# Five staging buffers for gate blocks, and the queries loaded head by head around the keys

## The chip, the cores and the metric

The kernel runs on all 8 cores of one Trainium2 chip. The metric is the device time in microseconds of the slowest core, one launch for the whole input. TensorE (PE) multiplies, VectorE (DVE), ScalarE (ACT) and GpSimd (POOL) do the elementwise work, and SyncE (SP) issues nearly all DMA transfers.

## What is computed

One decoder layer on x of 2048 tokens by 1024 features, float32:

```
h = rms_norm(x, norm_pre);  proj = h @ w_in
y_a = gdn_branch(...)          # gated delta rule, 4 heads of 128
y_b = diff_attn_branch(...)    # softmax(q1 k1) - lam * softmax(q2 k2), ALiBi, 4 heads
y_c = short_conv_branch(...)   # b * conv3(c * x_in)
branch_out = einsum('blkw,kwd->blkd', stack(y_a, y_b, y_c), w_branch)
gates  = sigmoid(merge_logits.reshape(bsz, seq, 3, 1024))     # merge_logits: last 3072 columns of proj
merged = sum(gates * branch_out, axis=2)
x = x + rms_norm(merged @ w_out, norm_post)
```

## The kernel before, in words

Each core owns 256 of the 2048 tokens (OWN = 256). It computes keys and values for all tokens ("full" blocks), but everything that belongs to its own tokens (the queries, the branch gates, the merge logits) only for these 256. Such a piece is an **own block**: 128 output features by 256 tokens, 24 matmuls (`own_part`, L1054: 8 feature tiles times three products of high and low halves). There are 56 of them in the list `OWNS` (L69). The last 24, numbers 32 to 55, are the **gate blocks**. This text numbers them 0 to 23, so gate block n is own block 32 + n.

**The path of an own block o.** SP loads its 512 KB of weights (`load_own`, L599), which it does once block o - 4 has been multiplied. ACT makes the high half (`own_high`, L1354), POOL the low half (`own_low`, L845), PE multiplies, and DVE scales the product out of PSUM (`take_own`, L1961). PE has two PSUM banks for this work up to own block 43, so it starts block o only when DVE has taken block o - 2 (L1061). A gate block isn't needed before the merge at the end, so DVE writes it into a **staging buffer** `gate_st[n % 2]`, and SP stores that to the DRAM tensor `gates` (`store_own`, L615). DVE may overwrite a buffer only when its store has landed:

```
need(dve, gate_out[n % 2], 16 * (n // 2))
scaled(gate_st[n % 2][:, :])
```

**Around the change.** The kernel goes through 17 steps of the delta rule (`for c in range(TILES + 1)`), with own blocks filled in between, and then through 8 attention items j = 0 to 7, two of 128 tokens for each head. Every engine runs its own program in a fixed order, so an instruction that waits holds back all that stands behind it on that engine.

- Step c = 15 computes gate blocks 1 and 2, step 16 gate blocks 3 to 6, and the lead-in of attention (j = -1) gate blocks 7 and 8. Item j = 0 has gate block 9, item j = 1 has 10 and 11, and so on.
- SP, at the end of c = 15, loads the queries `q_in` (two transfers, one for each half of the partitions) and the keys of head 0 `k_in` (two transfers, L629). Then, in step 16, it alternates the store of gate block n - 1 with the weights of block n + 4: first the store of 2, then the weights of 7, and so on up to the weights of 10. After `delta_over` (L542), which waits for both of DVE's `out_norm`, it loads the values of head 0 `v_in` (L633) and the keys of head 1, then the store of 6 and the weights of 11.
- DVE, in step 16: takes gate blocks 3 and 4, `out_norm(0)`, takes 5, `out_norm(1)`, takes 6, multiplies `y_c`. Then `biased(0, 0)` adds the ALiBi table to the scores of item 0, it takes 7, `biased(0, 1)`, takes 8, `invert(0)`, `biased(1, 0)`, `combine(0)` (the subtraction of the two maps, L2114), takes 9.
- ACT, in step 16: `out_square(1)`, `own_high` for gate block 7, `out_scale(1)` (which `out_norm(1)` needs), `own_high` for 8. In attention: `own_high` of 9 and 10, `exps(0, 0)`, half of the values, `exps(0, 1)`, the other half. Item 0: `own_high` of gate block 11, `exps(1, 0)`, `take_probs(0)`, `exps(1, 1)`.
- PE, at the end of step 16 and into attention: gate block 4, `out_product(1)`, 5, `out_squares(1)`, 6; then `scores(0, 0)` for three key groups (waits for `q_ld` and `k_ld`), gate block 7, the rest of item 0's scores, `turn_values(0)` (transposes, waits for `v_in`), gate block 8, the other half of them, `scores(1, 0)`, gate block 9, more scores, `turn_probs(0)`.

The queries in `q_in` take 1024 KB for each half of the partitions. The merge at the end reads the gates back (`load_gates`, L778). In rows, the helpers `tt` (L1735), `stt` (L1738), `f` (L1332) and POOL's `tt` (L835) stand for many operations, which are told apart by their tiles. L1201 is a score matmul, L1213 a transposition of values, L954 to L956 the three products of an own block.

Of the kernel before, what the change touches and what calls it, by code (L numbers as in the profile page):

```python
# [28 lines left out]
P = 128  # L29
# [18 lines left out]
MAPS = 2  # L48
# [140 lines left out]
def build(nc, x_pieces, x_own, consts_in, vecs_in, w_full, w_ab_in, w_own, alibi_in, a_log, dt_bias, lam_vecs,  # L189
          norm_post, w_branch, w_out, out):  # L190
    with ExitStack() as ctx:
        def sem(name):
            return ctx.enter_context(nc.semaphore(name))
# [12 lines left out]
        class Room:  # L206
# [5 lines left out]
            def __call__(self, name, shape, dt=F32):  # L212
# [11 lines left out]
        ident, ones, triu, mask_lo, mask_up, pair32 = [consts[:, n, :] for n in range(6)]  # L224
        vec = keep("vec", [P, VECS])
        diff_w = keep("diff_w", [P, 1])
        lam_in = keep("lam_in", [P, 4, QK_DIM])
        lam_s = keep("lam_s", [P, 4])
        neg_lam = keep("neg_lam", [P, 1])
        head_in = keep("head_in", [P, 2, H])  # L230
        tab = {n: keep("tab_" + n, [P, TILES * H]) for n in
               ("g", "cum", "ncum", "tot", "e_last", "k_decay", "lnb", "cumlnb", "ss", "lnss")}
        ab_cols = keep("ab_cols", [P, TILES, 4 * H])
        ab_sum = keep("ab_sum", [P, TILES, 2 * H])
        ab_exp = keep("ab_exp", [P, TILES, 2 * H])
        log_coef = keep("log_coef", [P, TILES, 2 * H])
        coef = keep("coef", [P, TILES, 2 * H])
        neg_coef = ab_exp[:, :, 0:H]
        cum_rows_sb = keep("cum_rows_sb", [TILES * H, P])
        w_ab = keep("w_ab", [P, KT, 4 * H], F32R)  # L240
        w_ab_raw = keep("w_ab_raw", [P, KT, 2 * H])
# [174 lines left out]
        def dram(name, shape):  # L416
# [27 lines left out]
        ow_ld, ow_hi, ow_lo, own_mm, own_evac = sems("ow_ld", 4), sem("ow_hi"), sem("ow_lo"), sem("own_mm"), sem("own_evac")  # L444

        first_x_ld = {0: ow_ld[1], 1: ow_ld[2], 2: x_ld[0], 4: ow_ld[3], 6: x_ld[1]}
        qa_done, qa_st, gate_out = sem("qa_done"), sems("qa_st", 2), sems("gate_out", 2)
        q_conv, silu_done = sem("q_conv"), sem("silu_done")

        C = {n: sem("c_" + n) for n in (  # L450
# [11 lines left out]

        A = {n: sem("a_" + n) for n in ("score", "biased", "top", "exp", "mix", "scaled", "probs", "turn",
                                        "turned", "pv", "sq", "rs", "on", "y",
                                        "alibi", "alibi_ld", "q_ld", "v_ld")}
        k_ld = sems("k_ld", 2)

        M = {n: sem("m_" + n) for n in ("wo_hi", "wo_lo", "y_hi", "y_lo", "wb_hi", "wb_lo", "mm",
# [89 lines left out]
        def _(sp):  # L558
# [56 lines left out]
            def store_own(o):  # L615
                if o < 0:
                    return
                kind, n, _ = OWNS[o]
                if kind == "qa":
                    sp.wait_ge(qa_done, n + 1)  # L620
                    sp.dma_start(q_parts[n], qa_hi[n % 2][:, :, :].bitcast(F32)
                                 ).then_inc(qa_st[n % 2], 16)
                elif kind == "gate":
                    sp.wait_ge(own_evac, o + 1)
                    sp.dma_start(gates[n // 3, n % 3], gate_st[n % 2][:, :]).then_inc(gate_out[n % 2], 16)

            def load_keys(h):
                for part in range(2):
# [115 lines left out]
            for c in range(TILES + 1):  # L744
                for o in CHUNK_OWNS[c]:
                    store_own(o - 1)
                    load_own(o + 4)
                if c + 2 < TILES:
                    load_chunk(c + 2)
                if c == TILES - 1:  # L750

                    early_over(sp)
                    all_stored(sp)
                    for half in range(2):
                        sp.dma_start(q_in[half * QK_DIM:(half + 1) * QK_DIM, :, :, :, :].rearrange("c h m t r -> c (h m) (t r)"),
                                     q_parts.rearrange("h (m c) t r -> c (h m) (t r)", m=MAPS)).then_inc(A["q_ld"], 16)
                    load_keys(0)
                if c == Q_ROWS:
                    sp.dma_start(alibi[:, :, :], alibi_in).then_inc(A["alibi_ld"], 16)
            delta_over(sp)  # L760
# [16 lines left out]

            def load_gates(d):  # L778
                need(sp, M["sum"], d - GATE_SLOTS + 1)
                for n in range(2):  # L780
                    sp.wait_ge(gate_out[n], 16 * len(range(n, 3 * (d + 1), 2)))
                sp.dma_start(gate_in[d % GATE_SLOTS][:, :, :], gates[d].rearrange("b p r -> p b r")
                             ).then_inc(gate_ld[d % GATE_SLOTS][0], 16)

# [166 lines left out]
        def _(pe):  # L951
# [240 lines left out]
            def scores(j, m, groups):  # L1192
                h, t = j // OWN_TILES, j % OWN_TILES
                if t == 0 and m == 0 and groups[0] == 0:
                    pe.wait_ge(k_ld[h % 2], 32 * (h // 2 + 1))
                for g in groups:
                    n = scores_before(j) + m * item_groups(j) + g
                    w = min(R, item_blocks(j) * P - g * R)
                    need(pe, A["biased"], n - SCORE_BANKS + 1)
                    for part in range(2):  # L1200
                        last = pe.matmul(bank[n % SCORE_BANKS][:, 0:w],  # L1201
                                         q_in[:, h, m, part, t * P:(t + 1) * P].bitcast(F32R),
                                         k_in[h % 2][:, m, g * R:g * R + w].bitcast(F32R),
                                         start=(part == 0), stop=(part == 1))
                    last.then_inc(A["score"], 1)
# [527 lines left out]
        def _(dve):  # L1733
# [227 lines left out]
            def take_own(o):  # L1961
# [32 lines left out]
                    dve.wait_ge(own_evac, o + 1)  # L1994
                    then(tt(y_own[:, 2 * H + n, :], sc_y[:, :], sc_x[:, 0:OWN], ALU.mult))
                elif kind == "gate":
                    need(dve, gate_out[n % 2], 16 * (n // 2))
                    scaled(gate_st[n % 2][:, :])
                else:
                    if kind == "zb" and n == 0:  # L2000
                        all_stored(dve)
# [266 lines left out]
```

## Time and profile before

| | us |
|---|---|
| median of 3 runs | 894.3 (890.42 to 894.75) |
| the profiled execution, its own time | 896.7 |
| its span on the slowest core (7) | 894.9 |
| spans of the 8 cores | 877.4 to 894.9 |
| PE busy, share of the span | 829.0 (93%) |
| DVE busy | 505.1 (56%) |
| ACT busy | 355.5 (40%) |
| POOL busy | 380.7 (43%) |

The page of the profile gives the busy time of each engine and, in its fourth part, the chain of work that ended last: on each link, the instruction or transfer that released the next. PE has 72% of that chain and DMA 14%; `DMA gates<-gate_st` alone has 4%. An engine's idle time matters only where it lies on this chain. A single transfer can appear with its issue and the time to its landing.

### The profile page before, as it was taken

The page shows a single profiled execution, that of the slowest core. Times are in us where ns is not written, and L with a number is a line of the kernel's source. Part 1 is how long each engine was busy: PE and PEld are TensorE (multiplying, and loading weights), DVE is VectorE, ACT ScalarE, POOL GpSimd, SP SyncE. Part 2 cuts the span into 40 slices and gives each one's busy share as a digit, 9 for nine tenths or more (in the row PEclk, how much of TensorE's full clock was granted, in tenths as well). Part 3 has the DMA queues.
Part 4 walks back from the last instruction along what each step waited for, and adds up shares of the span by engine and source line. Part 5 has one row for each costly group of instructions (what it writes and reads, how often), then busy time and mean ns, then how long its engine had stood idle before and what let it go on. Part 6 is the DMA issues. An engine that isn't in the chain of part 4 may idle for free.

```text
span 894.9 us, 13718 instructions; the slowest of 8 cores (877.4 to 894.9 us)
## 1 busy us (share of the span) xinstructions
PE 829.0 (93%) x5193; PEld 722.8 (81%) x5193; DVE 505.1 (56%) x936; ACT 355.5 (40%) x676; POOL 380.7 (43%) x226
## 2 busy tenths in 40 slices
PE   4999999999988999989999999999957899999887
PEld 3677888888866877878899999999957789989775
DVE  4893958665122279497823354645305665654992
ACT  5761222112555544201232433235324555656641
POOL 3781211110432443012367766667525466534750
PEclk9999999999999999999999999999987999999999
DMA  7421211133799887533797677667597566817931
GB/s 200 156 95 47 118 71 71 71 89 101 188 200 192 242 219 208 142 129 129 182 237 198 171 210 196 198 155 224 155 221 216 168 130 179 222 37 246 317 138 48
DMA packets 113874, 145.72 MB, mean 163 GB/s; under 512 B 32208, under 2 KB 80528, under 8 KB 110352
## 3 DMA queue, kind: packets, MB, share of 16 engines
q1 hardware_dynamic: 105088, 121.73, 49.8%
q10 hardware_dynamic: 8720, 23.11, 8.5%
q8 instruction: 42, 0.69, 0.3%
q14 instruction: 24, 0.20, 0.1%
HBM read 108.08 MB, written 36.73 MB: 162 GB/s over the span
## 4 chain that ended last, share of the span: by engine, by line
PE 72%; DMA 14%; DVE 6%; SPq 3%; issue 2%; ACT 2%; POOL 1%; DVEq 0%; ACTq 0%
PE bank L954 17%; PE bank L956 16%; PE bank L955 16%; PE bank L960 10%; DMA kT<-kv_saved 5%; DMA gates<-gate_st 4%; PE bank L1236 2%; PE bank L1201 2%; PE bank L1222 2%; PE bank L994 2%; DVE s_buf L1738 1%; PE bank L1156 1%; DMA stage<-x_pieces 1%; PE bank L1180 1%; DMA wb_raw<-w_branch 1%
## 5 line engine op out<-in xcount | busy, mean ns | idle before, releaser
L835 POOL TENSOR_TENSOR w_r<-w_slot,w_r 128x1024 fp32r<-128x1024 f32 x68 | 175.5, 2581 | 223.7 <-ACT w_r L1332 220.9
L954 PE MATMUL bank<-xT_hi,w_r 128*128 128x512 f32 x512 | 206.2, 403 | 15.1 <-DVE xT_lo L1738 9.7
L955 PE MATMUL bank<-xT_lo,w_r 128*128 128x512 f32 x512 | 201.5, 394 | 0.0
L956 PE MATMUL bank<-xT_hi,w_r 128*128 128x512 f32 x512 | 201.5, 393 | 0.0
L954 PE MATMUL bank<-xo_hi,w_r 128*128 128x256 f32 (+1 forms) x448 | 133.0, 297 | 12.4 <-DVE gate_st L1735 11.0
L1332 ACT ACTIVATE w_r<-w_slot 128x1024 fp32r<-128x1024 f32 (+1 forms) x74 | 74.7, 1030 | 167.1 <-DMA w_slot<-w_full 78.1
L954 PEld LDWEIGHTS bank<-xT_hi,w_r 128*128 128x128 f32 x512 | 97.7, 191 | 38.7 <-DVE xT_lo L1738 11.6
L955 PE MATMUL bank<-xo_lo,w_r 128*128 128x256 f32 (+1 forms) x448 | 128.3, 286 | 0.0
L956 PE MATMUL bank<-xo_hi,w_r 128*128 128x256 f32 (+1 forms) x448 | 127.9, 286 | 0.0
L956 PEld LDWEIGHTS bank<-xT_hi,w_r 128*128 128x128 f32 x512 | 97.4, 190 | 21.0
L955 PEld LDWEIGHTS bank<-xT_lo,w_r 128*128 128x128 f32 x512 | 97.5, 190 | 20.4 <-issue 1.0
L954 PEld LDWEIGHTS bank<-xo_hi,w_r 128*128 128x128 f32 x448 | 86.9, 194 | 15.3 <-issue 12.0
L955 PEld LDWEIGHTS bank<-xo_lo,w_r 128*128 128x128 f32 x448 | 87.0, 194 | 0.6 <-issue 0.2
L956 PEld LDWEIGHTS bank<-xo_hi,w_r 128*128 128x128 f32 x448 | 86.9, 194 | 0.0
L1738 DVE SCALAR_TENSOR_TENSOR stage<-raw,vec,stage 128x2048 f32<-128x2048 f32 x24 | 66.7, 2777 | 0.9
L835 POOL TENSOR_TENSOR raw<-raw,stage 128x512 fp32r<-128x512 f32 x16 | 17.9, 1119 | 90.3 <-ACT stage L1332 90.3
L1735 DVE TENSOR_TENSOR state<-state_d,bank 128x512 f32<-128x512 f32 x15 | 10.3, 687 | 69.9 <-PE bank L960 69.9
L835 POOL TENSOR_TENSOR pairM<-low,consts 128x512 f32<-128x512 f32 x16 | 20.7, 1293 | 67.6 <-DMA ktok<-ktok_all 67.6
L1735 DVE TENSOR_TENSOR inv_prod<-inv_Tt,inv_L 128x2 f32<-128x2 f32 (+45 forms) x122 | 45.3, 411 | 6.7 <-DMA inv_L<-low_all 6.6
L2100 DVE CUSTOM_DVE_ANT_0 s_buf<-bank,alibi 128x512 f32<-128x512 f32 x64 | 40.1, 669 | 13.6 <-PE bank L1201 13.3
L835 POOL TENSOR_TENSOR wb_lo<-wb_raw,wb_hi 128x512 fp32r<-128x512 f32 x24 | 37.4, 1587 | 18.0 <-ACT wb_hi L1332 18.0
L1738 DVE SCALAR_TENSOR_TENSOR xT_lo<-stage,vec,xT_hi 128x512 fp32r<-128x512 f32 x32 | 42.6, 1385 | 2.9 <-ACT xT_hi L1332 2.9
(214 smaller groups left out, 1478.8 us busy)
## 6 DMA issues: line engine op xcount, KB each, us to landing
w_slot<-w_own SPq DMA_DIRECT2D x56, 512.0 KB, 5.0
kv_saved<-stage ACTq DMA_DIRECT2D x8, 1024.0 KB, 3.9
k_in<-k_parts SPq DMA_DIRECT2D x8, 1024.0 KB, 15.7
w_slot<-w_full SPq DMA_DIRECT2D x14, 512.0 KB, 4.5
stage<-x_pieces SPq DMA_DIRECT2D x6, 1024.0 KB, 5.4
wb_raw<-w_branch SPq DMA_DIRECT2D x24, 256.0 KB, 7.2
kT<-kv_saved SPq DMA_DIRECT2D x16, 256.0 KB, 5.2
dec<-cum_rows SPq DMA_DIRECT2D x16, 256.0 KB, 5.9
```

The source lines that it names most:

```text
L835: return pool.tensor_tensor(out_, a, b, op)
L954: pe.matmul(dst, lhs[0], rhs[0], start=first, stop=False)
L955: pe.matmul(dst, lhs[0], rhs[1], start=False, stop=False)
L956: return pe.matmul(dst, lhs[1], rhs[0], start=False, stop=last)
L960: last = pe.matmul(dst[:, h * P:(h + 1) * P], lhs[:, h, :], rhs[:, h, :], start=True, stop=True)
L994: last = pe.matmul(bank[AB_BANK + rb][0:4 * H, :], w_ab[:, k, :], x[:, k, rb * R:(rb + 1) * R], start=start, stop=stop)
L1201: last = pe.matmul(bank[n % SCORE_BANKS][:, 0:w], q_in[:, h, m, part, t * P:(t + 1) * P].bitcast(F32R), k_in[h % 2][:, m, g * R:g * R + w] ...
L1222: last = pe.transpose(dst[:, k * P:(k + 1) * P], s_buf[j % 2][:, 0, at:at + P], ident)
L1332: return act.activation(out_, in_, func, **kw)
L1735: return dve.tensor_tensor(out_, a, b, op)
L1738: return dve.scalar_tensor_tensor(out_, a, s, b, op0, op1)
L2100: dve.tensor_tensor_reduce(s_buf[p][:, m, g * R:g * R + w], bank[n % SCORE_BANKS][:, 0:w], alibi[:, t, g * R:g * R + w], 1.0, -3e38, ALU.a ...
```

## The change

Gate blocks get five staging buffers in place of two. The three new ones lie over tables that are dead by then (`ab_cols`, `ab_sum`, `lam_in` and the tensors behind them, which are reordered for it). Three semaphores that have done their work serve the new stores, with a starting count. The queries are loaded in four transfers in place of two: head 0 (two halves, 256 KB each) ahead of the keys of head 0, heads 1 to 3 (two halves, 768 KB each) behind them. PE waits for the rest of the queries at the first scores of head 1.

```
+GATE_STS = 5
...
+        GATE_AT = keep.at
+        ab_cols = keep("ab_cols", [P, TILES, 4 * H])
+        ab_sum = keep("ab_sum", [P, TILES, 2 * H])
+        lam_in = keep("lam_in", [P, 4, QK_DIM])
...
+        room = Room(GATE_AT)
+        gate_st += [room(f"gate_st{n}", [P, OWN]) for n in range(2, GATE_STS)]
...
+        gate_out = [(s, 0) for s in sems("gate_out", 2)] + [(s, 64) for s in x_ld] + [(small_ld, 80)]
+
+        def gate_stored(e, n, times):
+
+            stored_by, before = gate_out[n]
+            e.wait_ge(stored_by, before + 16 * times)
...
-                    sp.dma_start(gates[n // 3, n % 3], gate_st[n % 2][:, :]).then_inc(gate_out[n % 2], 16)
+                    sp.dma_start(gates[n // 3, n % 3], gate_st[n % GATE_STS][:, :]).then_inc(gate_out[n % GATE_STS][0], 16)
+
+            def load_queries(first, end, loaded):
+
+                for half in range(2):
+                    sp.dma_start(q_in[half * QK_DIM:(half + 1) * QK_DIM, first:end].rearrange("c h m t r -> c (h m) (t r)"),
+                                 q_parts[first:end].rearrange("h (m c) t r -> c (h m) (t r)", m=MAPS)).then_inc(loaded, 16)
...
-                    for half in range(2):
-                        sp.dma_start(q_in[half * QK_DIM:(half + 1) * QK_DIM, :, :, :, :].rearrange("c h m t r -> c (h m) (t r)"),
-                                     q_parts.rearrange("h (m c) t r -> c (h m) (t r)", m=MAPS)).then_inc(A["q_ld"], 16)
+                    load_queries(0, 1, A["q_ld"])
                     load_keys(0)
+                    load_queries(1, H, A["q_rest_ld"])
...
                     pe.wait_ge(k_ld[h % 2], 32 * (h // 2 + 1))
+                    if h == 1:
+                        pe.wait_ge(A["q_rest_ld"], 32)
...
-                    need(dve, gate_out[n % 2], 16 * (n // 2))
-                    scaled(gate_st[n % 2][:, :])
+                    if n >= GATE_STS:
+                        gate_stored(dve, n % GATE_STS, n // GATE_STS)
+                    scaled(gate_st[n % GATE_STS][:, :])
```

SP's program at the end of c = 15 and into step 16, before. The row at L755 is the first half of the queries, the gates row behind the keys is the store of gate block 2, and the w_slot row after it loads the weights of gate block 7:

```order
L613 DMA w_slot_75<-w_own 128x1024 [waits own_mm]
L755 DMA q_in<-q_parts 64x8x512 [waits q_decayed,qa_st0,q_decays,qa_st1,q_sums,stored0,c_v_beta,stored1,c_k_dec,c_Tt]
L755 DMA q_in<-q_parts 64x8x512
L629 DMA k_in_171<-k_parts 64x2x2048 x2
L625 DMA gates<-gate_st_115 128x256 [waits own_evac]
L613 DMA w_slot_76<-w_own 128x1024 [waits own_mm]
```

The same place now:

```order
L626 DMA w_slot_75<-w_own 128x1024 [waits own_mm]
L643 DMA q_in<-q_parts 64x2x512 [waits q_decayed,qa_st0,q_decays,qa_st1,q_sums,stored0,c_v_beta,stored1,c_k_dec,c_Tt]
L643 DMA q_in<-q_parts 64x2x512
L648 DMA k_in_174<-k_parts 64x2x2048 x2
L643 DMA q_in<-q_parts 64x6x512 x2
L638 DMA gates<-gate_st_117 128x256 [waits own_evac]
L626 DMA w_slot_76<-w_own 128x1024 [waits own_mm]
```

Three quarters of the queries moved from ahead of the keys to behind them. The store of gate block 2 and the weights of gate block 7 stay behind all 4096 KB of queries and keys.

DVE's program in step 16, before, from gate block 3 on (resid rows belong to the delta rule, y_own rows are `out_norm`):

```order
L1735 TENSOR_TENSOR gate_st_116<-bank,rs_own 128x256 [waits gate_out1,own_mm]
L1735 TENSOR_TENSOR gate_st_115<-bank,rs_own 128x256 [waits gate_out0,own_mm]
L1735 TENSOR_TENSOR y_own<-bank,q_sq_163 128x4x128 [waits silu_done,q_rs]
L1738 SCALAR_TENSOR_TENSOR y_own<-y_own,vec,za 128x4x128 [waits q_on]
L1735 TENSOR_TENSOR gate_st_116<-bank,rs_own 128x256 [waits gate_out1,own_mm]
```

The same rows now:

```order
L1755 TENSOR_TENSOR gate_st_118<-bank,rs_own 128x256 [waits own_mm]
L1755 TENSOR_TENSOR gate_st_119<-bank,rs_own 128x256 [waits own_mm]
L1755 TENSOR_TENSOR y_own<-bank,q_sq_163 128x4x128 [waits silu_done,q_rs]
L1758 SCALAR_TENSOR_TENSOR y_own<-y_own,vec,za 128x4x128 [waits q_on]
L1755 TENSOR_TENSOR gate_st_115<-bank,rs_own 128x256 [waits gate_out0,own_mm]
```

Nothing changed its place on DVE. Gate blocks 0 to 4 wait for no store any more, and gate block n waits for the store of n - 5 instead of n - 2.

## Rows read from the trace of the kernel before

**Rows 1.** Waits by engine, whole span: us in total, times, longest us.
```profile
DVE gate_st L1735 <- DMA gates<-gate_st: 36.0, 4, 20.0
```

**Rows 2.** The chain that ended last, 640 to 725 us: start, us, what.
```profile
649.25 22.92 DMA gates<-gate_st
...
681.51 16.50 DMA gates<-gate_st
```

**Rows 3.** Windows of core 7: length, busy us (instructions), PE clock, DMA share, GB/s.
```profile
664.00:680.00 16.00, 7.16 (x34) 6.95 (x35) 5.48 (x8) 4.27 (x5) 5.39 (x3) 0.57 0.73 195
...
722.00:760.00 38.00, 37.69 (x289) 35.63 (x288) 21.77 (x57) 22.77 (x31) 24.06 (x11) 1.00 0.70 172
```

**Rows 4.** SP's timeline: start, us to issue, line, transfer.
```profile
646.35 1.30 SPq L755 DMA_DIRECT2D q_in<-q_parts  x2
647.70 1.51 SPq L629 DMA_DIRECT2D k_in<-k_parts  x2
...
651.86 0.33 SPq L613 DMA_DIRECT2D w_slot<-w_own  x1
...
678.70 0.56 SPq L633 DMA_DIRECT2D v_in<-v_saved  x1
...
682.60 0.34 SPq L613 DMA_DIRECT2D w_slot<-w_own  x1
```

**Rows 5.** DMA view at 651.8, 682.6 and 649.2 us: KB, us from issue to landing.
```profile
w_slot<-w_own SPq DMA_DIRECT2D x1, 512.0 KB, 21.3
...
w_slot<-w_own SPq DMA_DIRECT2D x1, 512.0 KB, 16.4
...
k_in<-k_parts SPq DMA_DIRECT2D x1, 1024.0 KB, 23.6
```

**Rows 6.** DVE's timeline: start, us, operation [idle before, released by].
```profile
672.27 0.43 DVE L1735 TENSOR_TENSOR gate_st<-bank,rs_own 128x256 f32<-128x256 f32 x1 [19.97 <-DMA gates<-gate_st]
...
676.25 1.02 DVE L1738 SCALAR_TENSOR_TENSOR y_own<-y_own,vec,za 128x512 f32<-128x512 f32 x1
678.34 0.43 DVE L1735 TENSOR_TENSOR gate_st<-bank,rs_own 128x256 f32<-128x256 f32 x1 [1.07 <-PE bank L956]
...
698.11 0.42 DVE L1735 TENSOR_TENSOR gate_st<-bank,rs_own 128x256 f32<-128x256 f32 x1 [11.55 <-DMA gates<-gate_st]
...
701.40 3.73 DVE L1738 SCALAR_TENSOR_TENSOR s_buf<-s_buf,att_small 128x1920 f32<-128x1920 f32 x1
```

**Rows 7.** PE's timeline.
```profile
672.84 0.55 PE L954 MATMUL bank<-xo_hi,w_r 128*128 128x256 f32 x1 [10.96 <-DVE gate_st L1735]
...
678.10 1.65 PE L1201 MATMUL bank<-k_in,q_in 128*128 128x512 f32 x6
682.41 1.91 PE L1201 MATMUL bank<-k_in,q_in 128*128 128x384 f32 x8
...
684.73 0.62 PE L1201 MATMUL bank<-k_in,q_in 128*128 128x384 f32 x2 [0.40 <-DVE att_small L2100]
...
687.86 1.28 PE L1213 MATMUL bank<-consts,v_in 128*128 128x128 f32 x8 [2.52 <-DMA v_in<-v_saved]
```

**Rows 8.** ACT's timeline.
```profile
673.19 1.06 ACT L1332 ACTIVATE w_r<-w_slot 128x1024 fp32r<-128x1024 f32 x1 [14.37 <-DMA w_slot<-w_own]
...
699.07 1.06 ACT L1332 ACTIVATE w_r<-w_slot 128x1024 fp32r<-128x1024 f32 x1 [4.20 <-DMA w_slot<-w_own]
...
709.53 2.00 ACT L1332 ACTIVATE s_buf<-s_buf,att_small 128x2048 f32<-128x2048 f32 x1
```

**Rows 9.** POOL's timeline, the low halves of gate blocks 7, 8 and 9.
```profile
674.33 8.55 POOL L835 TENSOR_TENSOR w_r<-w_slot,w_r 128x1024 fp32r<-128x1024 f32 x3 [15.97 <-ACT w_r L1332]
```

**Rows 10.** All 24 gate stores.
```profile
DMA to landing us min/median/max: 1.7/5.3/22.9
```

**Rows 11.** Core 5: its span, and gate block 8 on its DVE.
```profile
core 5: 893.3 us, clock 0.975
...
695.48 0.42 DVE L1735 TENSOR_TENSOR gate_st<-bank,rs_own 128x256 f32<-128x256 f32 x1 [9.93 <-DMA gates<-gate_st]
```

More of the change, by code:

```diff
@@ L226, in build @@
         diff_w = keep("diff_w", [P, 1])
-        lam_in = keep("lam_in", [P, 4, QK_DIM])
         lam_s = keep("lam_s", [P, 4])
@@ L232, in build @@
                ("g", "cum", "ncum", "tot", "e_last", "k_decay", "lnb", "cumlnb", "ss", "lnss")}
-        ab_cols = keep("ab_cols", [P, TILES, 4 * H])
-        ab_sum = keep("ab_sum", [P, TILES, 2 * H])
         ab_exp = keep("ab_exp", [P, TILES, 2 * H])
@@ L303, in build @@
         ATT_ROOM = room.at
+        room = Room(GATE_AT)
+        gate_st += [room(f"gate_st{n}", [P, OWN]) for n in range(2, GATE_STS)]
+        assert room.at <= GATE_AT + 3840
+        room = Room(ATT_ROOM)
         kT_own, cumB_own = tiles("kT_own", OWN_TILES), tiles("cumB_own", OWN_TILES)
@@ L446, in build @@
         first_x_ld = {0: ow_ld[1], 1: ow_ld[2], 2: x_ld[0], 4: ow_ld[3], 6: x_ld[1]}
-        qa_done, qa_st, gate_out = sem("qa_done"), sems("qa_st", 2), sems("gate_out", 2)
+        qa_done, qa_st = sem("qa_done"), sems("qa_st", 2)
+        gate_out = [(s, 0) for s in sems("gate_out", 2)] + [(s, 64) for s in x_ld] + [(small_ld, 80)]
+        def gate_stored(e, n, times):
+            stored_by, before = gate_out[n]
+            e.wait_ge(stored_by, before + 16 * times)
         q_conv, silu_done = sem("q_conv"), sem("silu_done")
@@ L464, in build @@
                                         "turned", "pv", "sq", "rs", "on", "y",
-                                        "alibi", "alibi_ld", "q_ld", "v_ld")}
+                                        "alibi", "alibi_ld", "q_ld", "q_rest_ld", "v_ld")}
         k_ld = sems("k_ld", 2)
@@ L779, in load_gates @@
                 need(sp, M["sum"], d - GATE_SLOTS + 1)
-                for n in range(2):
-                    sp.wait_ge(gate_out[n], 16 * len(range(n, 3 * (d + 1), 2)))
+                for n in range(min(GATE_STS, 3 * (d + 1))):
+                    gate_stored(sp, n, len(range(n, 3 * (d + 1), GATE_STS)))
                 sp.dma_start(gate_in[d % GATE_SLOTS][:, :, :], gates[d].rearrange("b p r -> p b r")
```

## The prediction

> **What bounds the kernel now.** I first read who waited for whom. VectorE stood still for 36.0 us in four waits for a gate store to land, up to 20.0 us in one [rows 1]. Whether that costs time is told by the chain of waits: two of these stores lie on it, with 22.92 and 16.50 us [rows 2]. The windows give the frame. From 664 to 680 us TensorE is busy for 7.16 of 16 us at a mean clock of 0.57, and from 722 us on it is the bound again, 37.69 of 38 us at full clock [rows 3]. So what is gained before 722 us lasts, and nothing behind it has to be gained.
>
> Why does a store of 128 KB take 23 us? SP issues 2 x 1024 KB of queries at 646.35 and 2 x 1024 KB of keys at 647.70 [rows 4], and the store of gate block 2 right behind them. The second half of the keys lands 23.6 us after its issue [rows 5], at 671.9, and the small store with it: transfers of one queue land about in the order of issue. VectorE may write gate block 4 only then, at 672.27 [rows 6]. TensorE, which has run out of PSUM banks, starts gate block 6 at 672.84 after 10.96 us idle [rows 7]. Later the same happens behind the values and keys of head 1: gate block 8 is taken at 698.11 after 11.55 us idle [rows 6].
>
> **The change, part by part.** With five buffers gate blocks 3 and 4 wait for no store, 5 to 8 wait for those of 0 to 3, which have landed when their turn comes. Both stalls go. What is late next decides.
>
> *First stall.* TensorE gets to gate block 6 at 672.84 - 10.96 = 661.9, and at full clock a block takes some 2.8 us (from 678.10 + 1.65 to 682.41 [rows 7]), so it is done at 664.7 instead of 678.1. The 4096 KB take from 646.35 to 671.9, 6.4 us for 1024 KB. Head 0 now needs 512 + 2048 KB of them, so its keys are there at about 646.35 + 16 = 662.3, and the three groups of scores run from 664.7 to 666.4. But then comes gate block 7. Its weights are issued at 651.86 [rows 4], behind all 4096 KB as before, and land 21.3 us later [rows 5], at 673.2. ScalarE splits them at 673.19 [rows 8], POOL needs 8.55 / 3 = 2.85 us from 674.33 [rows 9], so the block starts at 677.2. After 10.8 us idle TensorE is then at its lower level, 1.2 GHz, as the mean of 0.57 says of 664 to 680 us [rows 3]: the block needs what gate block 6 needed before after a like pause, 678.10 - 672.84 = 5.26 us, and ends at 682.4. Before, gate block 7 ended at 682.41. **Of the first stall nothing is left on TensorE.** The reordered queries do no more than fill the hole: with the old order the scores would run at about 672, still ahead of 677.2. I put that part at 0. Its cover is the wait for the weights. Without it, head 0's scores could start up to 671.9 - 664.7 = 7.2 us earlier by the new order.
>
> On VectorE `out_norm(1)` stays where it is, for `out_scale(1)` stands behind the weights of gate block 7 on ScalarE. It ends at 676.25 + 1.02 = 677.3. Gate block 6 is then taken at once, 1.0 us before 678.34 [rows 6].
>
> *Between.* The values of head 0 go out at 677.3 instead of 678.70 [rows 4], and the 512 KB of gate block 10's weights are long gone, which before went out 0.4 us ahead of them. From there to the weights of gate block 11, which land at 682.60 + 16.4 = 699.0 [rows 5], lie 512 + 1024 + 2048 + 128 + 512 KB in 20.7 us, 5.0 us for 1024 KB. So values and all behind them land 1.4 + 2.5 - 0.4 = 3.5 us earlier: the values at 684.3, not 687.8. TensorE ends its scores at about 685.3, as before (684.73 + 0.62), and turns the values then, not at 687.86 after 2.52 us idle [rows 7].
>
> *Second stall.* Turning takes 1.2 us, gate block 8 2.8 us, so VectorE takes it at 689.4 instead of 698.11. Behind it come the other turn and the scores of item 1 (2.6 us) and four steps of `biased`, so `combine(0)` starts at about 693.2, not 701.40 [rows 6], and ends at 696.9. Now ScalarE is late: it must first split gate block 11. Its weights land at 699.07 - 3.5 = 695.5 [rows 8], the split takes 1.1 us and the exponentials 2.0 us, so the first probabilities are taken at 698.7. Two of four pieces wait there already, and `exps(1, 1)` starts at 701.5 against 709.53 [rows 8]: **8.0 us earlier**. Then TensorE bounds again.
>
> Sum: 0 + 0 + 8.0. The remaining VectorE waits, 36.0 - 20.0 - 11.6 = 4.5 us, lie behind 722 us off the chain: 0. Reordered tables add no instruction: 0.
>
> *What the trace doesn't price.* Two more transfers of queries stand ahead of gate block 7's weights. Lower bound 0, for they carry the same bytes and SP has slack until 651.86. Upper bound: each costs as much as a gate store that meets an empty queue, 1.7 us [rows 10], together 3.4 us. I take 0, as with transfers in flight on both sides their fixed part is hidden; the row nearest to this is the first query issue, where four transfers went out in 3 us and landed as one stream. The Trainium skill (DMA: Bandwidth & Descriptors, Anatomy of one DMA — SWDGE (gpsimd) path) fits a transfer as 2.0 us plus its bytes. By that page, if it added up in a queue, my estimate of the gain would be 4 us, not 8; no row here shows whether it does.
>
> The other cores say the same. Core 5, span 893.3, takes gate block 8 at 695.48 after 9.93 us [rows 11], and is held by the same weights. I give it 7.5 us, so core 7 stays about level with it.
>
> The profiled execution took 896.7, so 888.7. It lies 2.4 above the median of the runs; against 894.3 the forecast is 886.3, say **886.5**. About 0.5%, 4.5 us, can be told from no change here, so faster means under 889.8.
>
> **The rivals.**
> - *Small gain.* The weights of gate block 11 land no earlier than 699.0, or the queries' split costs its 3.4 us. Then the first probabilities come at 702.2 instead of 705.9, or all is 3.4 us late: a gain of 3.7 to 4.6, about 890.3. For it: ScalarE waits for exactly this transfer before too (4.20 us [rows 8]). Against: 512 KB leave the queue ahead of it. Chance 0.19.
> - *Large gain.* TensorE is at 2.4 GHz for gate block 7 (2.5 us), or its weights don't wait for the last of the queries, whose 1536 KB now stand directly ahead of them: it needs only that the landing order loosens. Half of these bytes is 4.8 us at 6.4 us for 1024 KB, which moves everything from 677.2 on. Gain 10.5 to 13, about 882.5. Against: the small store stuck to the order within 0.3 us. Chance 0.13.
> - *Slower.* One mechanism: the queries in 2 KB rows, now behind the keys and next to the first gate stores, hold up the weights of gate block 7. ScalarE, `out_norm(1)`, the values and the next keys all hang on these, so each us later is a us lost. Break-even is 8 us later than 673.2. With the pace of the four transfers at half, they would land 25 us late, which nothing shows; at 1.5 times the time, 12.8 us late, 899. Chance 0.04.
> - *The change doesn't do what it says.* A gate block still meets its store: gate block 9 needs the store of 4, issued at about 657 behind the queries, landing by 677, and is due at 694. With 17 us of room, chance 0.01; then 894.
>
> **The numbers.** The forecast has 0.63, with its own range 884 to 889.7. Faster: 0.63 x 0.98 + 0.13 + a quarter of the small gain = 0.79; I keep 0.77, since core to core the median moves by 2 us. Same 0.19, slower 0.04. The range 881.0 to 891.5 takes in the small gain and most of the large.
>
> **What would show it.** Right: no VectorE wait for gate stores between 650 and 700 us; three score groups near 665 us, then TensorE idle until about 677 on the weights of gate block 7, and that block at half clock; ScalarE's wait for these ends at 673 as before; gate block 8 taken near 689 to 690; ScalarE's next weights at 695 to 696; a chain with `w_slot<-w_own` in the place of `gates<-gate_st`. Wrong: the weights of gate block 7 landing at another time than 673 by more than 1.5 us, a new DMA wait on the scores, or an idle TensorE after 722 us.

## The result, and the profile after

| | before | after |
|---|---|---|
| median of 10 runs each, same chip, us | 895.01 | 887.08 |
| lowest | 889.74 | 884.79 |
| ratio, 95% interval | | 0.9926 (0.9904 to 0.9948) |
| the profiled execution, its own time | 896.7 | 886.0 |
| its span on the slowest core | 894.9 (core 7) | 884.2 (core 1) |
| mean span of the 8 cores | 887.2 | 879.2 |

Medians are over all executions; the ratios here and below leave out those in which the cores of one die showed a lower granted clock and the time was some per cent longer, so a ratio is not quite the quotient of the two medians beside it. The kernel became faster by 0.5 to 1.0%; the forecast for 894.3 was 886.5, a ratio of 0.9913. A second measurement of the same two kernels (e5 below) gave less: 896.29 against 899.6, 0.9955 (0.9924 to 0.9986). The two intervals overlap between 0.9924 and 0.9948, and the forecast's 0.9913 lies inside the first alone.

The page of the profile after, its first part (busy time by engine) and its fourth (the chain that ended last, by engine and by line):

```profile
PE 828.8 (94%) x5193; PEld 723.5 (82%) x5193; DVE 503.9 (57%) x936; ACT 354.8 (40%) x676; POOL 381.7 (43%) x226
...
PE 72%; DVE 10%; DMA 9%; SPq 3%; ACT 2%; issue 2%; POOL 1%; DVEq 0%; ACTq 0%
PE bank L972 17%; PE bank L973 16%; PE bank L974 16%; PE bank L978 9%; DMA w_slot<-w_own 3%; DVE inv_prod L1755 2%; DMA kT<-kv_saved 2%; PE bank L1221 2%; PE bank L1256 2%; PE bank L1012 2%; PE bank L1242 2%; DVE inv_Tt L1943 1%; SPq L680 1%; DVE s_buf L1758 1%; PE bank L1174 1%
```

TensorE is as busy as before. DMA's part of the chain fell from 14% to 9%, and `DMA gates<-gate_st`, 4% before, is not on it any more. In the waits VectorE's line for gate stores [rows 1] is gone too. These are the lines on gate blocks' weights (whole span: us in total, times, longest us):

```profile
ACT w_r L1352 <- DMA w_slot<-w_own: 37.6, 8, 12.2
...
PE bank L972 <- POOL w_r L853: 13.9, 4, 8.5
```

The chain of core 1 from 640 to 725 us, which held two stores [rows 2], now has one transfer of that kind:

```profile
652.23 18.77 DMA w_slot<-w_own
```

These are the weights of gate block 7. By luck core 1 starts its first query load at 646.36, and core 7 before started it at 646.35 [rows 4], so their times can be set side by side. Core 7 is the slowest core of its run, though, and side by side with it the gain looks larger than it is in the mean over the cores, which the table below gives. The windows, columns as in [rows 3]:

```profile
664.00:680.00 16.00, 7.55 (x40) 6.45 (x39) 6.59 (x9) 4.98 (x6) 7.56 (x3) 0.79 0.91 292
```
```profile
675.00:677.00 2.00, 2.00 (x11) 2.00 (x11) 2.00 (x3) 1.06 (x1) 2.00 (x1) 0.50 0.16 39
...
696.00:704.00 8.00, 8.00 (x60) 7.37 (x60) 5.45 (x19) 6.60 (x10) 6.37 (x4) 1.00 0.35 134
```
```profile
722.00:760.00 38.00, 37.69 (x297) 36.01 (x295) 21.43 (x57) 24.36 (x36) 24.01 (x11) 1.00 0.77 194
```

From 664 to 680 us TensorE is hardly busier than before, 7.55 against 7.16 us: next to nothing of the first stall was won. Counted from each core's first query load, and in the mean over the 8 cores, TensorE starts the scores behind gate block 7 at 33.8 us, and did at 34.8 before. From 722 us on it is the bound, as before. SP's timeline, where the order of the queue is seen:

```profile
646.36 1.30 SPq L643 DMA_DIRECT2D q_in<-q_parts  x2
647.71 1.22 SPq L648 DMA_DIRECT2D k_in<-k_parts  x2
648.97 2.46 SPq L643 DMA_DIRECT2D q_in<-q_parts  x2
651.48 0.70 SPq L638 DMA_DIRECT2D gates<-gate_st  x1
652.23 0.43 SPq L626 DMA_DIRECT2D w_slot<-w_own  x1
675.08 0.33 SPq L652 DMA_DIRECT2D v_in<-v_saved  x1
```

The DMA view at 652.2 and 679.2 us (KB, us from issue to landing), to be read beside [rows 5]:

```profile
w_slot<-w_own SPq DMA_DIRECT2D x1, 512.0 KB, 18.8
```
```profile
w_slot<-w_own SPq DMA_DIRECT2D x1, 512.0 KB, 13.7
```

ScalarE, VectorE and TensorE of core 1, to be read beside [rows 6 to 8]. The first y_own row of VectorE is `out_norm(1)`, the gate_st rows are gate blocks 6 and 8, the last row is `combine(0)`; the last row of ScalarE is `exps(1, 1)`:

```profile
671.02 1.06 ACT L1352 ACTIVATE w_r<-w_slot 128x1024 fp32r<-128x1024 f32 x1 [12.18 <-DMA w_slot<-w_own]
...
692.96 1.06 ACT L1352 ACTIVATE w_r<-w_slot 128x1024 fp32r<-128x1024 f32 x1 [5.05 <-DMA w_slot<-w_own]
...
698.16 2.01 ACT L1352 ACTIVATE s_buf<-s_buf,att_small 128x2048 f32<-128x2048 f32 x1
```
```profile
673.34 0.69 DVE L1755 TENSOR_TENSOR y_own<-bank,q_sq 128x512 f32<-128x512 f32 x1 [11.84 <-ACT q_sq L1352]
...
674.98 0.41 DVE L1755 TENSOR_TENSOR gate_st<-bank,rs_own 128x256 f32<-128x256 f32 x1
...
686.38 0.42 DVE L1755 TENSOR_TENSOR gate_st<-bank,rs_own 128x256 f32<-128x256 f32 x1 [2.53 <-PE bank L974]
...
692.73 2.21 DVE L1758 SCALAR_TENSOR_TENSOR s_buf<-s_buf,att_small 128x1920 f32<-128x1920 f32 x1
```
```profile
664.56 1.54 PE L1221 MATMUL bank<-k_in,q_in 128*128 128x512 f32 x6
...
674.55 0.58 PE L972 MATMUL bank<-xo_hi,w_r 128*128 128x256 f32 x1 [8.45 <-POOL w_r L853]
...
679.17 2.43 PE L1221 MATMUL bank<-k_in,q_in 128*128 128x384 f32 x8
...
688.44 0.28 PE L972 MATMUL bank<-xo_hi,w_r 128*128 128x256 f32 x1
...
691.26 2.15 PE L1221 MATMUL bank<-k_in,q_in 128*128 128x512 f32 x8
```

The first scores ran at 664.56. Then TensorE stood 8.45 us until the low half of gate block 7 was there. ScalarE had waited 12.18 us for the weights of that block, and VectorE 11.84 us for ScalarE. The wait has moved from the store in front to the weights right behind it in the same queue.

Two cores are little, and a core starts its first query load anywhere between 635 and 655 us, in each run at another time. So all further comparisons of traces use this table: each core's times counted from the issue of its own first query load, then the mean over the 8 cores, in us. "w 7" and "w 11" are ScalarE's splits of the weights of gate blocks 7 and 11, "gate" rows are VectorE taking that block, "end" is the end of the core's span.

| | gate 4 | w 7 | gate 6 | gate 8 | w 11 | combine(0) | exps(1,1) | end |
|---|---|---|---|---|---|---|---|---|
| before | 24.8 | 25.7 | 30.7 | 48.7 | 49.7 | 52.0 | 60.0 | 243.8 |
| after | 10.1 | 25.6 | 29.5 | 41.0 | 47.0 | 47.3 | 52.7 | 237.5 |
| e1 | 10.1 | 25.7 | 29.7 | 41.4 | 47.1 | 47.8 | 54.7 | 239.1 |
| e2 | 24.2 | 25.2 | 29.8 | 49.0 | 50.2 | 52.3 | 60.3 | 245.3 |
| e3 | 10.1 | 26.0 | 30.0 | 41.6 | 48.1 | 47.9 | 53.5 | 239.1 |
| e4 | 10.1 | 17.5 | 21.4 | 34.5 | 42.3 | 40.8 | 47.6 | 235.8 |
| e5 | 10.1 | 25.8 | 29.8 | 41.4 | 47.3 | 47.7 | 53.4 | 238.3 |
| e6 | 10.1 | 17.8 | 21.8 | 33.6 | 41.0 | 40.0 | 46.2 | 230.1 |
| e7 | 10.1 | 17.6 | 21.6 | 33.5 | 34.9 | 39.9 | 45.1 | 229.0 |
| e8 | 16.9 | 17.9 | 21.9 | 41.7 | 44.1 | 45.0 | 56.3 | 240.5 |
| e9 | 10.1 | 26.0 | 30.0 | 41.6 | 47.4 | 47.9 | 53.4 | 237.7 |
| e10 | 24.5 | 25.5 | 30.1 | 48.4 | 49.7 | 51.8 | 57.5 | 242.1 |

### The profile page after: what moved, and what is told of

Its sections match the earlier page's. It is cut to its first block, busy times and chain, and to the rows that moved or that the text cites. A ratio compares the mean times of both kernels' runs of the same rounds, so it can differ in the third digit from the quotient of the medians.

```text
span 884.2 us, 13730 instructions; the slowest of 8 cores (874.1 to 884.2 us)
## 1 busy us (share of the span) xinstructions
PE 828.8 (94%) x5193; PEld 723.5 (82%) x5193; DVE 503.9 (57%) x936; ACT 354.8 (40%) x676; POOL 381.7 (43%) x226
## 4 chain that ended last, share of the span: by engine, by line
PE 72%; DVE 10%; DMA 9%; SPq 3%; ACT 2%; issue 2%; POOL 1%; DVEq 0%; ACTq 0%
PE bank L972 17%; PE bank L973 16%; PE bank L974 16%; PE bank L978 9%; DMA w_slot<-w_own 3%; DVE inv_prod L1755 2%; DMA kT<-kv_saved 2%; PE bank L1221 2%; PE bank L1256 2%; PE bank L1012 2%; PE bank L1242 2%; DVE inv_Tt L1943 1%; SPq L680 1%; DVE s_buf L1758 1%; PE bank L1174 1%
## 5 line engine op out<-in xcount | busy, mean ns | idle before, releaser
L972 PE MATMUL bank<-xT_hi,w_r 128*128 128x512 f32 x512 | 207.8, 406 | 17.8 <-DVE xT_lo L1758 11.6
L972 PE MATMUL bank<-xo_hi,w_r 128*128 128x256 f32 (+1 forms) x448 | 131.6, 294 | 9.8 <-POOL w_r L853 9.6
L972 PEld LDWEIGHTS bank<-xT_hi,w_r 128*128 128x128 f32 x512 | 98.8, 193 | 41.0 <-DVE xT_lo L1758 12.4
L974 PE MATMUL bank<-xo_hi,w_r 128*128 128x256 f32 (+1 forms) x448 | 126.3, 282 | 0.0
L974 PEld LDWEIGHTS bank<-xT_hi,w_r 128*128 128x128 f32 x512 | 98.4, 192 | 21.4
L972 PEld LDWEIGHTS bank<-xo_hi,w_r 128*128 128x128 f32 x448 | 85.1, 190 | 12.6 <-POOL w_r L853 10.4
L973 PEld LDWEIGHTS bank<-xo_lo,w_r 128*128 128x128 f32 x448 | 85.1, 190 | 0.8 <-issue 0.5
L974 PEld LDWEIGHTS bank<-xo_hi,w_r 128*128 128x128 f32 x448 | 85.0, 190 | 0.0
L853 POOL TENSOR_TENSOR raw<-raw,stage 128x512 fp32r<-128x512 f32 x16 | 17.5, 1092 | 90.3 <-ACT stage L1352 90.3
L853 POOL TENSOR_TENSOR pairM<-low,consts 128x512 f32<-128x512 f32 x16 | 20.8, 1302 | 63.8 <-DMA ktok<-ktok_all 63.8
L1755 DVE TENSOR_TENSOR raw<-bank,rs_pre 128x512 f32<-128x512 f32 x36 | 23.8, 684 | 37.7 <-PE bank L974 31.7
```

The costliest lines, as they stand in the source:

```text
L853: return pool.tensor_tensor(out_, a, b, op)
L972: pe.matmul(dst, lhs[0], rhs[0], start=first, stop=False)
L973: pe.matmul(dst, lhs[0], rhs[1], start=False, stop=False)
L974: return pe.matmul(dst, lhs[1], rhs[0], start=False, stop=last)
L1755: return dve.tensor_tensor(out_, a, b, op)
```

## The experiments

Ratios are to the kernel before on the same chip, with their 95% interval. e1 to e4 ran on one chip, e5 to e8 on a second, e9 and e10 on a third.

**e1, the buffers alone.** The change without the reordering of the queries:

```diff
-                    load_queries(0, 1, A["q_ld"])
+                    load_queries(0, H, A["q_ld"])
                     load_keys(0)
-                    load_queries(1, H, A["q_rest_ld"])
...
-                    if h == 1:
-                        pe.wait_ge(A["q_rest_ld"], 32)
```

> Five buffers, queries in two transfers ahead of the keys as before. Theory A (all of the gain is the buffers; the reordered queries only fill a hole that ends with the weights of gate block 7): ratio to before 0.991 to 0.993, the same as the full change (0.9926); in the trace the scores of item 0 start at about 672 instead of 664.6, gate block 7 still starts when its weights are split, 674 to 677. Rival B (getting head 0 early matters, half of the gain or more is the new order): ratio 0.996 or more.

Measured: 892.77 against 899.05, 0.9932 (0.9902 to 0.9961). Within the interval all of the gain is there without the reordering. In the mean over the cores TensorE starts head 0's scores at 24.6 us instead of 18.2, as the queries of all heads are now ahead of the keys, and yet it starts gate block 7 at 29.3 against 29.1: the early scores only fill the hole. In the table e1 is within 0.5 us of the full change up to `combine(0)`, and 2.0 us later at `exps(1,1)`; that difference is looked into in e9.

**e2, the reordering alone.**

```diff
-GATE_STS = 5
+GATE_STS = 2
```

> The new order of queries and keys with two buffers. Theory A: nothing moves, for TensorE reaches the scores only after gate block 6, which waits for gate block 4 to leave PSUM, which waits for the store of gate block 2 behind all 4096 KB; ratio 1.000 +- 0.002, VectorE's waits for stores as before, about 20 and 11 us. Rival B: ratio 0.996 or less.

Measured: 899.3 against 899.05, 1.001 (0.9984 to 1.0036). VectorE's waits for gate stores are back:

```profile
DVE gate_st L1755 <- DMA gates<-gate_st: 34.2, 3, 18.1
```

So moving three quarters of the queries behind the keys is worth nothing by itself, and next to nothing beside the buffers.

**e3, three buffers.** `GATE_STS = 3` in the full change.

> The full change with three buffers. Gate block 5 then waits for the store of 2 (lands at about 672), which ends before out_norm(1) can start anyway (673), gate block 8 for the store of 5, issued ahead of the values, and gate block 9 for the store of 6, behind the keys of head 1, about 693, when it is due at 695. Theory A: ratio 0.991 to 0.994, no loss of over 1 us against five. A rival (each buffer counts, the DVE wait of 11 us for gate block 5 costs): 0.996 or more.

Measured: 895.85 against 899.05, 0.9955 (0.9923 to 0.9987). The middle lies above what was expected, but the full change itself, measured again (e5), came to the same 0.9955, and the traces agree: `exps(1,1)` at 53.5 and 53.4. Gate block 5 is then taken at 25.1 instead of 14.7, after waiting for its store, yet gate block 6 hangs on gate block 7's weights anyway. The rival's ratio (0.996 or more) lies inside the interval; its mechanism doesn't hold, for the wait is there, 12.5 us in the mean, and costs nothing at gate block 6 (30.0 against 29.8 in e5). Three buffers do what five do, as far as 0.3% can be told.

**e4, the rest of the queries behind the weights of gate block 11.** Does anything pass the bytes ahead of it in the queue? Here heads 1 to 3 stand ahead of none of the weights that are waited for:

```diff
-                    load_queries(1, H, A["q_rest_ld"])
...
+                    if o == FIRST_ATT_OWN:
+                        load_queries(1, H, A["q_rest_ld"])
```

> The full change, and heads 1 to 3 of the queries (1536 KB) moved from ahead of the weights of gate block 7 to behind the weights of gate block 11. Theory A (what took the place of the store is the landing of the weights of gate block 7): they land 7 to 8 us earlier, at about 664 to 665 on the clock of the other traces; the hole on TensorE shrinks from 10 to 3 us, out_norm(1), the values and the keys of head 1 move up by 6 to 7 us; time about 6 us under the full change, ratio 0.985 to 0.988. Rival C (the next stall, ScalarE waiting for the weights of gate block 11, or the queries of head 1 late, eats it): ratio 0.991 to 0.994, the gain of the full change and no more.

Measured: 889.78 against 899.05, 0.9887 (0.9846 to 0.9928), just above theory A's range, and the interval reaches into rival C's: both are at work. With 1536 KB fewer ahead, the weights of gate block 7 are there at 17.5 instead of 25.6, and everything to `exps(1,1)` is 5 to 8 us earlier. ScalarE of core 1:

```profile
662.54 1.06 ACT L1353 ACTIVATE w_r<-w_slot 128x1024 fp32r<-128x1024 f32 x1 [3.89 <-DMA w_slot<-w_own]
```

But at the end only 1.7 us remain (235.8 against 237.5). The queries are now late for item 2. TensorE of core 1, the second half of heads 1 to 3 in the DMA view (issued at 671.4), and TensorE's windows around that place:

```profile
701.91 2.90 PE L1222 MATMUL bank<-k_in,q_in 128*128 128x512 f32 x6 [4.14 <-issue]
```
```profile
q_in<-q_parts SPq DMA_DIRECT2D x1, 768.0 KB, 30.5
```
```profile
690.00:700.00 10.00, 4.36 (x24) 2.76 (x22) 5.92 (x14) 6.54 (x8) 4.24 (x2) 0.98 1.06 211
700.00:710.00 10.00, 8.09 (x45) 7.54 (x46) 3.61 (x12) 2.98 (x5) 4.71 (x3) 0.68 0.45 163
```

The view names no releaser ("issue"), but the landing does: 671.4 + 30.5 = 701.9, and on all 8 cores these scores start within 0.1 us of it, after holes of 2.2 to 4.1 us. From 700 to 710 us, behind the hole, the granted clock is 0.68 in the mean.

**e5, the full change again**, unchanged, beside e6 to e8 on one chip.

> The full change once more, so that the next three can be read against it on one chip. All theories: ratio 0.991 to 0.995.

Measured: 896.29 against 899.6, 0.9955 (0.9924 to 0.9986).

**e6, only head 1 there, heads 2 and 3 behind the values of head 1.** On top of e4:

```diff
-                        load_queries(1, H, A["q_rest_ld"])
+                        load_queries(1, 2, A["q_rest_ld"])
...
                     load_values(h + 1)
+                    if h == 0:
+                        load_queries(2, H, A["q_last_ld"])
...
-                    if h == 1:
-                        pe.wait_ge(A["q_rest_ld"], 32)
+                    if h in (1, 2):
+                        pe.wait_ge(A[("q_rest_ld", "q_last_ld")[h - 1]], 32)
```

> As e4_rest_late, but only head 1 of the queries (512 KB) goes out behind the weights of gate block 11, and heads 2 and 3 behind the values of head 1. In e4_rest_late TensorE then stood 3 to 4 us before the first scores of item 2, about 50 us after the first query load, on what the trace calls issue. Theory D (that stand was the 1536 KB of late queries): the scores of item 2 start 3 to 5 us earlier, ratio 0.981 to 0.986. Rival E (it is the keys of head 1 or ScalarE's wait for the weights of gate block 11 that decides there): the stand moves by under 1 us, ratio 0.987 to 0.991.

Measured: 886.02 against 899.6, 0.9847 (0.9807 to 0.9887). No core has a hole before the scores of item 2 any more, and the lead at `exps(1,1)` (46.2 against 53.4 in e5) is now kept to the end: 230.1 against 238.3.

**e7, the keys of head 1 behind the weights of gate block 11 too.** On top of e6:

```diff
             load_values(0)
-            load_keys(1)
...
                     if o == FIRST_ATT_OWN:
+                        load_keys(1)
                         load_queries(1, 2, A["q_rest_ld"])
```

> As e6_head1_late, and the keys of head 1 (2048 KB) moved behind the weights of gate block 11 too. Theory D: these weights land about 8 us earlier, so ScalarE's wait of 6 to 7 us for them goes, exps(1, 0) is bound by the scores, and the keys land at about 40 us after the first query load, still ahead of item 2; 2 to 4 us faster than e6_head1_late. Rival F: the keys are then late for item 2, no gain or a loss against e6_head1_late.

Measured: 883.74 (880.54 to 884.96) against 899.6, 0.9823 (0.9789 to 0.9857). It has the lowest median of all, though its interval, from 4 executions, overlaps that of e6: 12.6 us below the full change on the same chip, 15.9 below the kernel before. SP and ScalarE of core 5, whose queries start at 651.14:

```profile
674.05 0.33 SPq L652 DMA_DIRECT2D v_in<-v_saved  x1
676.64 0.33 SPq L626 DMA_DIRECT2D w_slot<-w_own  x1
677.02 1.23 SPq L648 DMA_DIRECT2D k_in<-k_parts  x2
678.29 1.26 SPq L643 DMA_DIRECT2D q_in<-q_parts  x2
```
```profile
687.69 1.07 ACT L1355 ACTIVATE w_r<-w_slot 128x1024 fp32r<-128x1024 f32 x1
```

The weights of gate block 11 stand behind the values alone, and ScalarE no longer waits for them. Over e6 that gave 1.1 us in the traces, where 2 to 4 were expected, and the ratios can't tell it: at `combine(0)` TensorE and VectorE are no earlier (39.9 against 40.0).

**e8, e4 with two buffers.** `GATE_STS = 2`.

> e4_rest_late with two buffers. Theory A says a store waits for the bytes issued ahead of it: with 2560 KB instead of 4096 KB ahead, the store of gate block 2 lands at 16 to 18 us after the first query load, gate block 4 is taken then (25 us before the change), so the first stall shrinks from 20 to some 12 us and no longer; the second stays, 8 to 12 us, but begins earlier. Ratio 0.991 to 0.996: order alone gives half of the gain or more. Rival G (the store's delay is a matter of its own, writes behind reads, not of the bytes ahead): the first stall stays near 18 us, ratio 0.998 or more.

Measured: 894.18 against 899.6, 0.9946 (0.9915 to 0.9977). VectorE of core 2, whose queries start at 642.02, takes gate blocks 4 and 8:

```profile
659.46 0.43 DVE L1756 TENSOR_TENSOR gate_st<-bank,rs_own 128x256 f32<-128x256 f32 x1 [11.50 <-DMA gates<-gate_st]
...
682.53 0.42 DVE L1756 TENSOR_TENSOR gate_st<-bank,rs_own 128x256 f32<-128x256 f32 x1 [9.21 <-DMA gates<-gate_st]
```

With 2560 KB instead of 4096 KB ahead of the first store, VectorE takes gate block 4 at 16.9 instead of 24.8. The order of the bytes alone, with most queries behind the weights of gate block 11, is worth 0.9946, near the 0.9932 of the buffers alone: it shortens the first stall, the buffers remove the second.

**e9 and e10, a collision of VectorE with POOL.** In the trace of before `combine(0)` takes 3.71 to 3.73 us on all 8 cores, in that of after 2.21 us on all 8. In e1 it is 2.21 on four cores, and 3.58 to 4.38 on the other four. One of each kind, VectorE and POOL of cores 4 and 1 of e1:

```profile
684.25 4.38 DVE L1755 SCALAR_TENSOR_TENSOR s_buf<-s_buf,att_small 128x1920 f32<-128x1920 f32 x1
```
```profile
684.25 2.36 POOL L852 TENSOR_TENSOR w_r<-w_slot,w_r 128x1024 fp32r<-128x1024 f32 x1 [3.70 <-ACT w_r L1349]
```
```profile
694.39 2.21 DVE L1755 SCALAR_TENSOR_TENSOR s_buf<-s_buf,att_small 128x1920 f32<-128x1920 f32 x1
```
```profile
695.82 3.03 POOL L852 TENSOR_TENSOR w_r<-w_slot,w_r 128x1024 fp32r<-128x1024 f32 x1 [5.12 <-ACT w_r L1349]
```

Whoever starts first keeps its usual time. The other ends, within 0.2 us, as if it had begun when the first was done: 684.25 + 2.36 + 2.21 = 688.8, measured 688.6; and 694.39 + 2.21 + 2.36 = 699.0, measured 698.9. The Trainium skill (SBUF — State Buffer, SBUF: two separate sides) says that VectorE with two SBUF inputs and GpSimd reading SBUF share a port pair as "an exclusive lock, not a bandwidth split"; by that rule, the traces agree. The test makes POOL's low half of gate block 11 wait until `combine(0)` is done, in e9 on top of e1, in e10 on top of the kernel before:

```diff
                     second_map(j)
+                    if j == 0:
+                        pool.wait_ge(A["probs"], 1)
```

> e1_buffers_only, where POOL makes the low half of gate block 11 only after combine(0). In e1_buffers_only that split began beside combine(0) on 4 of 8 cores: there combine took 3.6 to 4.4 us instead of 2.21 and the clock was 0.83 in the 10 us after. Theory H (beside this operation of POOL VectorE's takes longer, the hole on TensorE grows by as much, and TensorE comes back at its lower level): combine(0) takes 2.21 us on all 8 cores, the clock stays 1.00, exps(1, 1) starts at 52 to 54 us after the first query load on every core (54.7 in the mean in e1_buffers_only); the ratio falls by 0.001 to 0.003 against e1_buffers_only. Rival I (the slow cores have another cause): the same spread of cores as there.

> The kernel before, with the same wait on POOL and nothing else. There combine(0) took 3.71 to 3.73 us on all 8 cores with the split of gate block 11 running, and the clock was 0.54 to 0.96 afterwards. Theory H: combine(0) takes 2.21 us, exps(1, 1) starts 2 to 4 us earlier than the 60.2 us in the mean of before, and time falls by 2 to 4 us, ratio 0.995 to 0.998, so this much of the change's gain was this collision ending. Rival I: no movement of exps(1, 1) by over 1 us, ratio 0.999 to 1.002.

Measured: e9 891.59 against 898.75, 0.9933 (0.99 to 0.9965); e10 900.82 against 898.75, 0.9993 (0.9947 to 1.0039). Neither ratio shows the fall that was expected (0.001 to 0.003 against e1, and 0.995 to 0.998): the times say nothing here, for 2 us lie inside these intervals. The traces do: `combine(0)` takes 2.21 us on all 8 cores of both. In e9 `exps(1,1)` comes at 53.4, as in e5, so 1.3 of e1's 2.0 us were this collision; the other 0.7 us is what e5 is later than after. In e10 it comes 2.5 us earlier than before, though `combine(0)` starts only 0.2 us earlier. VectorE and POOL of core 1 of e10:

```profile
706.72 2.21 DVE L1740 SCALAR_TENSOR_TENSOR s_buf<-s_buf,att_small 128x1920 f32<-128x1920 f32 x1
```
```profile
709.01 2.39 POOL L835 TENSOR_TENSOR w_r<-w_slot,w_r 128x1024 fp32r<-128x1024 f32 x1 [2.93 <-DVE s_buf L1740]
```

The 1.5 us on VectorE itself are not all of it: TensorE waits for `combine(0)`, and in the trace of before its granted clock right after that wait is 0.50:

```profile
706.00:708.00 2.00, 2.00 (x9) 1.70 (x8) 1.64 (x7) 1.14 (x2) 0.00 (x0) 0.50 0.19 66
```

In after the window from 696 to 704 us shows 1.00.

The change ends this collision at item 0 alone. At item 1 `combine(1)` (128x2048, 2.34 us on all 8 cores of e4) takes 4.00 us in the mean of after and 3.76 before, behind POOL's low half again. VectorE and POOL of core 1 of after:

```profile
703.22 4.00 DVE L1758 SCALAR_TENSOR_TENSOR s_buf<-s_buf,att_small 128x2048 f32<-128x2048 f32 x1
```
```profile
702.70 6.75 POOL L853 TENSOR_TENSOR w_r<-w_slot,w_r 128x1024 fp32r<-128x1024 f32 x2
```

`combine` of items 1 to 7 together takes 20.8 us there and 19.3 before. What it would give to keep POOL away from them was not tried.

## Why the prediction was right, and where it was not

*First stall, 0.* Right. The first scores were forecast for 664.7 and ran at 664.56; in the mean VectorE takes gate block 6 1.2 us earlier (30.7 to 29.5; 1.0 was forecast), and TensorE is 0.9 us earlier behind gate block 7. The reordering at 0 is right as well (e2, e9).

*The weights of gate block 7 at 673.2.* On core 1 they landed at 671.0, 2.2 us early and beyond the 1.5 us that the prediction had set as its own test. The mean over the cores is 25.7 before and 25.6 after, so the wait for them is as long as the prediction said, and what was off is the reading of one core's time as another's: cores differ by up to 2.3 us here (24.6 to 26.9).

*Its duration at half clock.* Nearly. The granted clock was 0.50 until 678 us and 1.00 in the next us, and the block took 679.17 - 674.55 = 4.6 us instead of 5.26.

*Two more transfers at 0.* Right: with them ahead the weights were there no later (25.7 and 25.6). The Trainium skill fits one DMA issued by GpSimd as 2.0 us plus its bytes (DMA: Bandwidth & Descriptors, Anatomy of one DMA — SWDGE (gpsimd) path); in this queue of SP those 2.0 us do not add up from transfer to transfer. The bytes do: e4 took 1536 KB away and won 8.1 us, 5.4 us for 1024 KB.

*Gate block 8, 8.7 us earlier.* It came 7.7 us earlier in the mean, 9.7 on core 7. Here too core 7 was read as all cores: its wait of 2.52 us for the values before the first turn [rows 7] was 0.9 us in the mean, so less could be won.

*From there to `combine(0)`, 3.8 us.* **This step failed.** It took 6.3 us in the mean (41.0 to 47.3) and 6.35 on core 1, against 3.3 before. The prediction put "the other turn and the scores of item 1 (2.6 us) and four steps of `biased`" there, and left out gate block 9, which stands on TensorE between the first and the last scores of item 1: from 688.44 to 691.26, 2.8 us. Before, it did not show, since TensorE computed it while VectorE stood at gate block 8's store. These two rows are TensorE of core 7 before, first matmul of gate block 9 and the scores behind it; VectorE's wait ended at 698.11 [rows 6]:

```profile
695.40 0.28 PE L954 MATMUL bank<-xo_hi,w_r 128*128 128x256 f32 x1
...
699.52 2.57 PE L1201 MATMUL bank<-k_in,q_in 128*128 128x512 f32 x8 [1.14 <-DVE att_small L2100]
```

Work that hides under a wait comes back onto the path when the wait goes. So `combine(0)` gained 4.7 us, not 8.2: 1.0 us of that is gate block 8, 2.5 this step.

*The weights of gate block 11, 3.5 us earlier.* They were there 2.7 us earlier in the mean, 4.6 on core 7.

*From `combine(0)` to `exps(1,1)`, 8.3 us.* This term was missed too, on the other side: 8.0 before, 5.4 after. The prediction took the 3.73 us of `combine(0)` [rows 6] as its duration, and it was 2.21 and a wait for POOL. It also had ScalarE take 6.0 us from the split of gate block 11 to `exps(1,1)` (695.5 to 701.5), where 5.2 is what it takes when nothing else is late. By e10 the collision is worth 2.5 us with the clock that follows from it.

*The sum, 8.0.* The lead at `exps(1,1)` was 7.3 us in the mean and 9.5 on core 7. By stretches, the forecast was 1.0 us too good at gate block 8 and 2.5 us too good from there to `combine(0)`, and 2.9 us too bad behind it, which leaves 7.4. That the last two nearly cancel is luck. The prediction's sum did not even run through `combine(0)`: it had that over at 696.9 and ScalarE, held by the weights of gate block 11, at 698.7, so that most of the missing gate block would have stayed hidden. In after the two waits end almost together. `exps(1,1)` starts 5.20 us behind ScalarE's split of gate block 11 on cores 1 and 5, and 5.28 us behind `combine(0)` on the other six, and none of them is more than 1.1 us later than the other wait alone would make it. And 2.5 of the 7.3 us came from the end of a collision that no term of the sum names: against e10, which is before without it, after leads by 4.8 us (57.5 to 52.7).

*The time.* It fits better than these steps deserve. The mean span fell by 8.0 us, but 1.8 us of that lie ahead of the first query load (643.4 to 641.6 us), where the change does nothing. The leads over before at the end of the table are 6.3 us in after, 5.5 in e5, 6.1 in e9 and 4.7 in e1 and e3, and the five ratios, of kernels that have the same first stall, go from 0.9926 to 0.9955: all above the forecast's 0.9913, and only the intervals of after, e1 and e9 reach down to it.

*TensorE the bound behind 722 us, the gain lasts.* To within 1.0 us: at the end 6.3 of the 7.3 us are left, with no VectorE wait for stores or new hole that I could put it down to. Where this 1.0 us goes stays open; the 1.6 us that `combine` of items 1 to 7 takes longer lie in that stretch, but no run takes them away alone. In e9 the loss is less, 6.1 of 6.6 us are left.

*The rivals.* "Small gain" named the right engine: ScalarE does wait for the weights of gate block 11 (5.05 us on core 1), and e5's 0.9955 would be its number; the traces don't separate e5 from after in mechanism (53.4 and 52.7), save for one core of e5 on which the collision is back (3.98 us). "Large gain" did not occur, but its mechanism is real: e4 and e6 are the case in which those 1536 KB don't stand ahead, and there it is 8 us. "Slower" and "doesn't do what it says" have nothing for them in any trace.

## What to carry to other kernels

Size a set of staging buffers by the time from a store's issue to its landing behind whatever was queued ahead of it, and remember that the load behind that store waits just as long: when the buffers cure the first wait, the next one is in the same queue, and only another order of the bytes helps (e7 has 0.9823 where the buffers alone have 0.9932). Before summing a gain, list everything the waited-for engines did during the wait, since it is on the path afterwards. Before using an elementwise operation's duration, compare it with others of its size in the same trace, and not only on other cores: `combine(0)` had 3.71 to 3.73 us on all 8 cores of before, and `combine(2)` of the same size 2.21 on core 7. If one is longer, see what GpSimd was reading then.

## What was not expected of the hardware

- One SP queue let its transfers land in the order of issue in ten of the twelve traces, from the first query load on for 60 us; in e6 and e7 queries landed ahead of a load issued before them, by 2.3 us at most (e7, core 0: the values of head 1 at 695.6, the queries behind them at 693.3). A store of 128 KB landed 22.9 us after its issue with 4096 KB ahead [rows 2], and VectorE could take gate block 4 at 24.8 us (4096 KB ahead) or 16.9 us (2560 KB ahead, e8) after the first query load.
- VectorE's 128x1920 operation with two SBUF inputs takes 2.21 us alone, and 3.53 to 4.38 us when POOL's 128x1024 operation starts first (before, e1, e2, e5, e8); POOL's takes 2.38 alone and 2.9 to 4.4 when it comes second (after, e1).
- The granted clock was 0.50 right behind holes of 8.45 us (after, core 1) and 0.57 in the mean around one of 10.96 us [rows 3, 7]; gate block 7 and gate block 6 then took 4.6 and 5.26 us, where one at 1.00 takes 2.8.
